# A hybrid SSM and attention layer on eight cores: first two tiles loaded whole, and another order of work in the SSD stage

**Profile.** One profiled execution on the slowest core, in us unless ns is written; L12 is line 12 of the kernel. 1 busy time (PEld: TensorE's weight loads), 2 busy tenths in 40 slices (PEclk: granted clock), 3 DMA queues, 4 the chain that ended last, 5 costly groups with the idle time before them and its releaser, 6 DMA issues.

```text
span 3846.2 us, 57686 instructions; the slowest of 8 cores (3809.6 to 3846.2 us)
## 1 busy us (share of the span) xinstructions
PE 3298.3 (86%) x19536; PEld 1843.6 (48%) x19536; DVE 1992.2 (52%) x2997; ACT 1445.5 (38%) x2315; POOL 974.4 (25%) x1016
## 2 busy tenths in 40 slices
PE   0598999999999888467777789799899999999999
PEld 0244444444444444245554455366565665646534
DVE  0466777666666655356656666411443343434327
ACT  1445555555555543234434355411221120202351
POOL 0003333323333220444544345400200000000014
PEclk9999999999999987778898899699899999999999
DMA  8412333323333422421220321155343535444335
GB/s 181 116 42 84 92 96 93 97 84 88 90 96 106 117 75 56 111 54 23 56 45 12 67 34 29 30 111 112 66 76 61 91 60 92 81 73 72 66 64 135
DMA packets 105207, 301.27 MB, mean 78 GB/s; under 512 B 12408, under 2 KB 56536, under 8 KB 101720
## 3 DMA queue, kind: packets, MB, share of 16 engines
q0 software_dynamic: 33952, 140.33, 20.6%
q1 hardware_dynamic: 70968, 157.24, 14.1%
HBM read 429.45 MB, written 8.39 MB: 114 GB/s over the span
## 4 chain that ended last, share of the span: by engine, by line
PE 65%; DVE 9%; DMA 8%; issue 8%; ACT 5%; POOL 3%; DVEq 0%; SPq 0%; ACTq 0%; POOLq 0%
PE psum L474 16%; PE psum L1696 16%; PE psum L1707 8%; PE psum L1613 6%; DMA arena<-xT 5%; PE psum L806 5%; PE psum L1873 3%; DMA arena<-x_rows 3%; PE psum L1349 2%; PE psum L413 2%; DVE arena L1064 2%; DVE arena L544 1%; POOL arena L302 1%; PE psum L489 1%; PE psum L500 1%
## 5 line engine op out<-in xcount | busy, mean ns | idle before, releaser
L474 PE MATMUL psum<-arena 128*128 128x483 bf16 x4800 | 1076.7, 378 | 6.4 <-DVE arena L318 6.4
L544 DVE SCALAR_TENSOR_TENSOR arena<-psum,arena 128x480 f32<-128x480 f32 x900 | 641.9, 713 | 378.6 <-ACT arena L514 348.8
L474 PEld LDWEIGHTS psum<-arena 128*128 128x128 bf16 x4800 | 470.4, 100 | 504.1 <-issue 38.7
L1696 PE MATMUL psum<-arena 128*128 128x344 bf16 x4224 | 625.7, 310 | 12.1 <-DVE arena L1769 12.0
L1696 PEld LDWEIGHTS psum<-arena 128*128 128x128 bf16 x4224 | 411.0, 97 | 226.5 <-issue 20.6
L514 ACT ACTIVATE arena<-psum,arena 128x480 f32<-128x480 f32 x300 | 224.3, 748 | 438.2 <-PE psum L474 438.2
L806 PE MATMUL psum<-arena 128*128 128x345 bf16 (+1 forms) x1920 | 329.3, 329 | 14.7 <-DVE arena L1064 13.0
L1707 PE MATMUL psum<-arena 128*128 128x512 bf16 x1408 | 315.4, 384 | 10.0 <-DVE arena L1778 5.8
L1726 ACT ACTIVATE arena<-psum,arena 128x1026 f32<-128x1026 f32 x88 | 106.2, 1207 | 565.3 <-PE psum L1696 565.3
L1747 DVE SCALAR_TENSOR_TENSOR arena<-psum,arena 128x1026 f32<-128x1026 f32 x88 | 113.2, 1286 | 335.3 <-ACT arena L1726 335.3
L806 PEld LDWEIGHTS psum<-arena 128*128 128x128 bf16 x1920 | 198.0, 104 | 131.8 <-issue 20.8
(11 more groups left out here) (216 smaller groups left out, 4003.3 us busy)
## 6 DMA issues: line engine op xcount, KB each, us to landing
arena<-x_rows SPq DMA_DIRECT2D x120, 484.0 KB
arena<-xT SPq DMA_DIRECT2D x240, 241.5 KB, 4.4
arena<-w_up POOLq DMA_DIRECT2D x88, 512.0 KB, 5.1
arena<-w_down POOLq DMA_DIRECT2D x32, 704.0 KB, 6.8
arena<-w_ssd POOLq DMA_DIRECT2D x40, 512.0 KB, 7.5
arena<-w_out POOLq DMA_DIRECT2D x16, 1024.0 KB, 8.6
arena<-w_qk POOLq DMA_DIRECT2D x20, 512.0 KB, 5.2
arena<-xT SPq DMA_DIRECT2D x48, 171.0 KB, 2.9
```

The lines of the kernel that those rows point to most:

```text
L474: i_ = pe.h.matmul(out=ps_pj[c % 4][:, 0:NC], lhsT=Wp[:, i, k, :], rhs=xn[ti % 3][:, k, :], start=k == 0, stop=k == 15)
L544: ve.h.scalar_tensor_tensor(out=acc1[c % 4][:, :], in0=ps_pj[c % 4][:, k:k + TL], scalar=cw[:, cblk, k:k + 1], in1=acc1[c % 4][:, :], op0= ...
L1696: i_ = pe.h.matmul(out=bank(F % 2 * 3 + tt)[:, 0:344], lhsT=wup[F % 5][:, k, :], rhs=xn2[:, k, 342 * tt:342 * tt + 344], start=k == 0, sto ...
```

**Timings so far.**

- median of 3 runs: 3836.77 us
- the profiled execution's own time: 3847.23 us
- its span (slowest core, core 5): 3846.2 us
- spans of the eight cores: 3809.6 to 3846.2 us
- TensorE busy: 3298.3 us, 86%
- VectorE, ScalarE, GpSimd busy: 1992.2, 1445.5, 974.4 us
- moved by DMA in the first slice (96 us): 181 GB/s
- TensorE busy in 0 to 140 us: 10.93 us
- TensorE, VectorE, ScalarE busy in 1750 to 1800 us (SSD): 41.22, 33.21, 21.19 us of 50

**Reference program.**

```python
a_in = _rmsnorm(h, attn_norm_g[i])
z, xbc, dt_raw, q, k, v = jnp.split(a_in @ w_in[i], [o1, o2, o3, o4, o5], axis=-1)
xbc = jax.nn.silu(_causal_dwconv(xbc, conv_w[i], conv_b[i]))
xs, bm, cm = jnp.split(xbc, ...)
dt = jax.nn.softplus(dt_raw + dt_bias[i])
y = _ssd(xs_h, dt, a_neg, bm, cm) + d_skip * xs_h     # chunked scan, state carried
y = y * jax.nn.silu(z)
y_ssm = _rmsnorm(y by groups of 512, ssm_norm_g)
y_att = _swa_sinks(qh, kh, vh, sinks[i])
h = h + concat([y_ssm, y_att]) @ w_out[i]
h = h + (jax.nn.silu(g_ff) * u_ff) @ w_down[i]        # causal conv over three tokens on g_ff, u_ff
h = h + jax.nn.sigmoid(_rmsnorm(h, ple_norm_g) @ w_ple_gate) * _rmsnorm(p @ w_ple_proj, ple_post_g)
```

**Modification.** Prefix: tiles 0 and 1 are each loaded whole, in four transfers, into memory that is not used yet (tile 1's lies in the place of the last weight blocks, whose loads wait until it has been read). Their norms are computed from the same data: ScalarE squares each slice of 128 channels, TensorE sums over partitions with a matrix of ones, ScalarE takes Ln and Exp on the full width. The four B blocks are loaded one by one and tile 0's are computed before tile 1's. TensorE waits for each scaled slice by itself. The small dt chain moves one place later. SSD: the three decay matmuls of a step and their exponentials, two of which ran in the next step, all run at the end of their own step, between the z units; the Ln/Exp of the gated norm moves ahead of the z SiLUs; the dt results move to another PSUM bank, and two waits of the chunk output go with it; one state update on VectorE moves behind a convolution.

```diff
-    blk = lambda c: (c % 2, c // 2) if c < 40 else divmod(c, 20)
+    blk = lambda c: divmod(c, 4) if c < 8 else (c % 2, c // 2) if c < 40 else divmod(c, 20)
...
+    raw = [ar.at(XN_OFF + 32 * NC, [128, 16, NC], F32)[0], ar.at(WP_OFF + 12 * 4096, [128, 16, NC], F32)[0]]
...
     def pool_prefix():
         po.h.dma_start(out=Wdt[:, :, :], in_=w_dt[:, :, :]).then_inc(s_w[0].sem, 16)
-        po.h.dma_start(out=Wp[:, 0:4, :, :], in_=w_pre[:, 0:4, :, :]).then_inc(s_w[1].sem, 16)
+        for i in range(4):
+            po.h.dma_start(out=Wp[:, i, :, :], in_=w_pre[:, i, :, :]).then_inc(s_wb[i].sem, 16)
+            for q in range(4):
+                po.wait_ge(s_raw[0][q], 16)
         for j in range(8):
+            if j == 4:
+                po.wait_ge(v_xn, 32)
...
     def sp_prefix():
-        for ti in range(NTI):
+        for t in range(2):
+            for q in range(4):
+                sy.h.dma_start(out=raw[t][:, 4 * q:4 * q + 4, :], in_=xT[:, 4 * q:4 * q + 4, t * TL:t * TL + NC]).then_inc(s_raw[t][q].sem, 16)
...
+        for ti in range(2, NTI):
...
+    def act_sq0(ti):
+
+        for k in range(16):
+            n = 16 * ti + k
+            ac.wait_ge(s_raw[ti][k // 4], 16)
+            ac.wait_ge(p_q0, n - 2)
+            ac.h.activation(out=sq0[n % 3][:, :], in_=raw[ti][:, k, :], func=AF.Square).then_inc(a_q0.sem, 1)
+        ac.wait_ge(p_q0, 16 * (ti + 1))
+        ac.wait_ge(v_xn, 16 * ti)
+        ac.h.activation(out=rstdb[:, :], in_=ps_rb(ti)[:, 0:NC], func=AF.Ln, scale=1.0 / D, bias=EPS).then_inc(a_l0.sem, 1)
+        ac.wait_ge(a_l0, ti + 1)
+        ac.h.activation(out=rstdb[:, :], in_=rstdb[:, :], func=AF.Exp, scale=-0.5).then_inc(a_rb.sem, 1)
+
+    def pe_sq0(ti):
+        for k in range(16):
+            n = 16 * ti + k
+            pe.wait_ge(a_q0, n + 1)
+            pe.h.matmul(out=ps_rb(ti)[:, 0:NC], lhsT=ones[:, :], rhs=sq0[n % 3][:, :], start=k == 0, stop=k == 15).then_inc(p_q0.sem, 1)
...
         for c in range(NB + 2):
+            if c == 4:
+                act_sq0(1)
...
-    b_dt = bank(5)
+    b_dt = bank(4)
...
     def pe_dt(tt):
         xm_ready(tt)
-        pe.wait_ge(v_ytk, 3 * (tt - 1))
+        pe.wait_ge(a_e, 6 * tt)
...
         pe.wait_ge(v_ytk, C)
-        pe.wait_ge(v_tk, min(T + 2, 3))
-        pe.wait_ge(a_dcb, min(T + 2, 3))
...
             if chunks:
                 pe_chunk_in(T - 1, 0)
-                pe_seg(T - 1, 1)
             U(1)
             if chunks:
                 pe_chunk_in(T - 1, 1)
-                pe_seg(T - 1, 2)
...
             U(7)
             if chunks:
                 pe_chunk_state(T - 1, 2)
+            if T < 12:
+                pe_seg(T, 0)
             U(8)
             if chunks:
                 pe_yt(T - 1, 0)
+            if T < 12:
+                pe_seg(T, 1)
             U(9)
             if chunks:
                 pe_yt(T - 1, 1)
             if T < 12:
-                pe_seg(T, 0)
+                pe_seg(T, 2)
...
                 act_silum(T, 4)
+            if T >= 2:
+                act_rg(T - 2)
             if chunks:
                 act_sbf(T - 1, 2)
             if P:
                 act_zsilu(T, 0)
                 act_silum(T, 5)
                 act_zsilu(T, 1)
+            if P:
+                act_seg(T, 0)
                 act_zsilu(T, 2)
+                act_seg(T, 1)
                 act_zsilu(T, 3)
+                act_seg(T, 2)
             if chunks and T % 3 and T < 12:
                 act_sbf(T, 0)
-            if T >= 2:
-                act_rg(T - 2)
-            if P:
-                act_seg(T, 0)
...
                 dve_chunk_out(T - 1, 0)
-                dve_state2(T - 1, 0)
             if T < 2:
                 dve_xm(T + 1, range(3, 5))
             if P:
                 dve_tapm(T, 3)
             if chunks:
+                dve_state2(T - 1, 0)
```

More of the change, by code:

```diff
@@ L190, in dve_setup @@
         ve.wait_ge(v_setup, V_SETUP)
+    WP_OFF = ar.top
     Wp = ar.alloc([128, 20, 16, 128], BF16)
@@ L217, in build_nc @@
     s_w = [sem(f"wpre_loaded{i}") for i in range(10)]
+    s_wb = [s_w[1]] + [sem(f"wpre_b_loaded{i}") for i in range(1, 4)]
     s_msk = sem("msk_loaded")
@@ L228, in build_nc @@
                                     sem("dve_state"))
-    blk = lambda c: (c % 2, c // 2) if c < 40 else divmod(c, 20)
-    cidx = lambda ti, i: 2 * i + ti if ti < 2 else 20 * ti + i
-    n_bt = lambda ti, i: 1 + (2 * i + ti if ti < 2 else 4 * ti + i)
+    blk = lambda c: divmod(c, 4) if c < 8 else (c % 2, c // 2) if c < 40 else divmod(c, 20)
+    cidx = lambda ti, i: 4 * ti + i if ti < 2 and i < 4 else 2 * i + ti if ti < 2 else 20 * ti + i
+    n_bt = lambda ti, i: 1 + 4 * ti + i
     n_xs = lambda ti, b: 1 + (2 * b + ti if ti < 2 else 16 * ti + b)
@@ L236, in build_nc @@
     cblk_of = lambda i: (16 + i) if i < 4 else (i - 4)
+    raw = [ar.at(XN_OFF + 32 * NC, [128, 16, NC], F32)[0], ar.at(WP_OFF + 12 * 4096, [128, 16, NC], F32)[0]]
+    s_raw = [[sem(f"raw{t}_loaded{q}") for q in range(4)] for t in range(2)]
+    a_q0, p_q0, a_l0 = sem("act_square0"), sem("pe_sumsq0"), sem("act_rstdln0")
     KSEQ = (0, 7, 1, 8, 2, 9, 3, 10, 4, 11, 5, 12, 6, 13, 14, 15)
+    sq0 = [ar.alloc([128, NC], BF16) for _ in range(3)]
     v_xn_of = lambda ti: 16 * min(ti, 2) + KD1 * max(ti - 2, 0)
@@ L244, in xslot @@
         if k < KD1:
-            n = KD1 * ti + k
+            n = KD1 * (ti - 2) + k
             return xd[n % 3], s_xd[n % 3], n // 3 + 1
-        n = (16 - KD1) * ti + k - KD1
+        n = (16 - KD1) * (ti - 2) + k - KD1
         return xp[n % 3], s_xp[n % 3], n // 3 + 1
@@ L252, in xfreed @@
         width, k0 = (KD1, 0) if k < KD1 else (16 - KD1, KD1)
-        n = width * ti + k - k0 - 3
+        n = width * (ti - 2) + k - k0 - 3
         if n < 0:
             return v_xn, 0
-        t3, k3 = n // width, n % width + k0
-        if t3 < 2:
-            return v_xn, 16 * t3 + KSEQ.index(k3) + 1
+        t3, k3 = n // width + 2, n % width + k0
         if k < KD1:
@@ L312, in dve_xn @@
     def dve_xn(ti, k):
-        buf, s_x, n = xslot(ti, k)
         ve.wait_ge(a_rb, ti + 1)
-        ve.wait_ge(s_x, 16 * n)
+        if ti < 2:
+            src = raw[ti][:, k, :]
+            ve.wait_ge(v_xn, 16 * ti)
+        else:
+            buf, s_x, n = xslot(ti, k)
+            src = buf[:, :]
+            ve.wait_ge(s_x, 16 * n)
         if ti >= 3:
             ve.wait_ge(p_pj, cidx(ti - 3, 19) + 1)
-        ve.h.scalar_tensor_tensor(out=xn[ti % 3][:, k, :], in0=buf[:, :], scalar=vec[:, V_GA + k:V_GA + k + 1],
+        ve.h.scalar_tensor_tensor(out=xn[ti % 3][:, k, :], in0=src, scalar=vec[:, V_GA + k:V_GA + k + 1],
                                   in1=rstdb[:, :], op0=ALU.mult, op1=ALU.mult).then_inc(v_xn.sem, 1)
@@ L329, in sp_prefix @@
     def sp_prefix():
-        for ti in range(NTI):
+        for t in range(2):
+            for q in range(4):
+                sy.h.dma_start(out=raw[t][:, 4 * q:4 * q + 4, :], in_=xT[:, 4 * q:4 * q + 4, t * TL:t * TL + NC]).then_inc(s_raw[t][q].sem, 16)
+            sy.wait_ge(v_dt, 3 * (t - 1) + 1)
+            sy.h.dma_start(out=mskt[:, :], in_=msk[:, t * TL + 3:t * TL + NC]).then_inc(s_msk.sem, 16)
+        for ti in range(2, NTI):
             s0, m = ti * TL, ti - NTI + 2
@@ L349, in build_nc @@
     XMT = ((0, 504, 126), (504, 342, 86), (846, 342, 86))
-    rows_of = lambda ti: 8 * ti + 8 * max(ti - NTI + 2, 0)
-    mrows_of = lambda m: 8 * (NTI - 1 + 2 * m) if m < 2 else 8 * (NTI + 2)
+    rows_of = lambda ti: 8 * (ti - 2) + 8 * max(ti - NTI + 2, 0)
+    mrows_of = lambda m: 8 * (NTI - 3 + 2 * m) if m < 2 else 8 * NTI
     def mrow(m, c):
@@ L363, in act_rows @@
         ac.h.activation(out=xr[H % 3][0:rows, :], in_=xr[H % 3][0:rows, :], func=AF.Square, accum_out=dst).then_inc(a_sq.sem, 1)
+    def act_sq0(ti):
[14 more added lines that the diff above has]
+            pe.h.matmul(out=ps_rb(ti)[:, 0:NC], lhsT=ones[:, :], rhs=sq0[n % 3][:, :], start=k == 0, stop=k == 15).then_inc(p_q0.sem, 1)
     def act_front(ti, f):
+        tn = ti - 2
         if f < 8:
-            ac.wait_ge(v_ss, ti)
+            ac.wait_ge(v_ss, tn)
             act_rows(rows_of(ti) + f, RC, ss8[0:RC, f // 2, f % 2:f % 2 + 1])
         elif f == 9:
-            ac.wait_ge(v_ss, ti + 1)
-            ac.wait_ge(p_rb, ti)
+            ac.wait_ge(v_ss, tn + 1)
+            ac.wait_ge(p_rb, tn)
             ac.h.activation(out=rs4[0:RC, :], in_=ss4[0:RC, :], func=AF.Ln, scale=1.0 / D, bias=EPS).then_inc(a_rln.sem, 1)
-            ac.wait_ge(a_rln, ti + 1)
+            ac.wait_ge(a_rln, tn + 1)
             ac.h.activation(out=rs4[0:RC, :], in_=rs4[0:RC, :], func=AF.Exp, scale=-0.5).then_inc(a_rs.sem, 1)
         elif f == 10:
-            ac.wait_ge(p_rb, ti + 1)
+            ac.wait_ge(p_rb, tn + 1)
             ac.wait_ge(g_xn, g_xn_of(ti))
@@ L379, in act_front @@
             ac.h.activation(out=rstdb[:, :], in_=ps_rb(ti)[:, 0:NC], func=AF.Copy).then_inc(a_rb.sem, 1)
-        elif f == 18:
```

(84 more changed lines are left out.)

**Effect.** Faster: a run takes 6.2% less time than it did.

The changed kernel takes 0.9378 of the time of the kernel before, with a 95% interval of 0.9338 to 0.9419. Of 3837 us that is 239 us less, about 3598 us (3595.80 and 3599.92 us were measured). Some executions of both kernels had a whole die at a lower clock and took longer; they are left out of every comparison here.

The account below looks back on a forecast made before the run. The prediction took the start, where TensorE waits for data, and the SSD stage to bound the change: 3837 - 85 (start) - 88 (SSD waits) + 20 (table loads) - 5 (decay table) = 3679 us, given as 3680, between 3645 and 3735.

Parts of the forecast that it names:

- The start: Kernel start, where TensorE waits for data: five projection blocks done at about 80 us instead of about 169, 85 us less.
- The SSD stage: SSD stage: 88 us saved from waits and slow units, 20 us charged for table loads, 5 us gained at the decay table.
- The step that named the wait: SSD, 11 tiles: TensorE waits 69.9 us before the last output transposes, behind ScalarE's late Ln/Exp and VectorE's four scalings.
- The charge of 20 us for table loads: SSD, ScalarE: interleaving exponentials with SiLUs adds about six table loads of 1.28 us per tile; 20 us of them charged.
- The term for the decay table: SSD: the 20.0 us TensorE waited for the decay table is mostly behind VectorE's late transfers; 5 us goes.
- the two priced stretches: The start, where TensorE waits for data (85 us less), and the SSD stage (88 and 5 less, 20 more).

Follow-up runs that it names:

- the full move: The kernel before with only the dt chain moved: dt matmuls, their Exp/Ln and VectorE's scan one block later, decay matmul two; ratio 0.9762, 91 us less.

**Why the prediction was right in direction and too small.**

The forecast was 3680 us, 157 us less, between 3645 and 3735 us. The measured time is 3598 us, 239 us less: faster, as forecast, but 47 us under the low end of the range.

The gain has three parts, each measured alone. With the whole loads of the first two tiles and their new norms alone the kernel took 68 us less. With the dt chain of the prefix stage moved alone it took 91 us less. With the SSD stage's new order alone it took 80 us less. Together that is 239 us. The main cause of the miss is a term that the sum did not have: the place of the dt chain, those 91 us.

**The missing term.** The sum held a start and an SSD term and put the move of the dt chain (its matmuls and scan by one block, its decay matmul by two) at nothing, without a reason. Yet it decides something in every tile. The small dt projection of the next tile needs all its sixteen scaled slices, and GpSimd finished the last of them 3 to 5 us after TensorE had come there; two blocks later TensorE stood again, 2.1 us, for VectorE's scan. In the ten tiles with the wait for GpSimd the dt matmuls then took 4.8 to 5.4 us instead of 3.4. The block behind the second wait took 5.1 us instead of 3.5 in some tiles only. From tile 3 to tile 12 of the core with the longest span these come to 4.25 + 2.08 + 1.61 + 0.37 = 8.3 us per tile on average, the last being two slow blocks in nine tiles. The tile got 8.2 us shorter (88.3 to 80.1 us). As a new wait of 0.7 us for the decay table came in as well, some 0.6 us of this came from elsewhere. One block of other work, 3.5 us, in front of the dt matmuls hides most of the wait for GpSimd: with the dt chain moved and nothing else it fell from 41.9 to 10.8 us, the kernel took 0.9762 of the time before, and the tiles 81.2 us. With the new loads alone and the dt chain in its old place the tiles still took 88.6 us. TensorE's waits in the prefix would have shown it: 41.9 us for GpSimd in ten waits and 29.8 us for VectorE in fifteen stood in the trace of before.

**The start, 85 us forecast, 68 measured alone.** The mechanism held: whole loads of the first two tiles take the place of the chain through rings of three. Tile 0 was close to the forecast (first block done at 44.9 us, 45 forecast; the first four at 59.9, 57 forecast). What tile 1 costs was undersized. Its squares stand in ScalarE's list behind block 3, the dt chain's functions and the decay table of tile 0, with four table loads of 1.28 us between 57.4 and 64.8 us, and so began at 65.8 us and not at 57; they then waited 3.5 us for the last quarter of tile 1's data, at 75.3. Five blocks were done at 91.9 us instead of 80. For the kernel before, the forecast named 169 us as the end of five blocks; the fifth ended at 165.4 us, and its 85 us are right only with this number.

**The SSD stage, 73 us forecast, 80 measured alone.** The forecast took 88 us for one wait per step and the slow unit behind it, charged 20 us for added table loads, and gave 5 us for the decay table. The step that named the wait held: the gated norm's Ln and Exp, at the end of ScalarE's step, held up VectorE's scalings and so the last output transposes. Moving these two instructions alone, with the decay matmuls in their old places, gave 82 us, and the wait fell from 69.9 to 3.0 us. The slow first unit behind this wait went with it: 4.16 us at a granted clock of 0.63 (1815 to 1820 us of the kernel before), 2.52 us in the step shown after. The charge of 20 us for table loads was too much for the total: with all of the SSD part the units took 9.6 us longer than with the norm moved alone, and 4.9 us came back between them and attention. The term for the decay table held neither way: with all of the SSD part its waits went altogether, 20.8 us and not 5, but 24.5 us of other waits for ScalarE came in.

The Trainium skill, "ScalarE: Activation LUTs", section "What ACT_TABLE_LOAD costs", gives about 1283 ns for a table load, and a drain that makes it 2.66 us for each switch. The first figure agrees with all loads here (mean 1283 ns). The second isn't seen in the kernel after: a SiLU's load started at 1613.01 us and the SiLU itself at 1614.30, 1.29 us later, right behind two exponentials.

**The range.** Its low end was put 35 us under the forecast, as if the two priced stretches were the whole change. A hunk that had not been priced should either have had a row or have widened the range.

**What to carry to other kernels.**

Price every hunk of a diff, the small ones too: look up each instruction that moves in the table of waits, since on engines that run in order a move by one place can hide a wait that comes back in every tile. A wait costs more than its idle time where the matmuls behind it run slower, here some 2 us on top of 6.3 per tile. And what an engine computes for another one belongs in its list as soon as its inputs are there, ahead of work that nobody waits for: two instructions moved so gave as much as the whole rearranged stage.

**What the runs showed that was not expected.**

Whether the matmuls behind a wait run slower does not follow from the length of the wait alone. In the prefix stage of the kernel before, on the core with the longest span, TensorE stood 2.1 to 2.4 us for VectorE's scan in twelve tiles. The next block of sixteen matmuls took 5.13 us in three of them (granted clock 0.69 from 602 to 606 us, so partly at the lower level of 1.2 GHz) and 3.47 us in nine. On core 6 it was slow in five of thirteen. Behind the waits of 3.1 to 5.2 us for GpSimd the sixteen dt matmuls were slow in ten tiles of ten, and on core 6, behind 2.3 to 3.5 us, in seven of ten. With the whole dt chain only one block later the wait for the scan was 0.96 us in ten tiles, and the block behind it was never slow. That run still kept the tile time of the full move, 81.2 us: the second block of the decay matmul trades the 0.96 us for a wait of 0.7 us for the decay table.

In the profile of the kernel before, cores 4 and 5 ran the end of the prefix at a granted clock of 0.81 of full speed while TensorE was busy without a break. The window of core 5 (us, busy us of TensorE, of its weight loads, of VectorE, ScalarE and GpSimd, then the granted clock, the DMA share and GB/s):

```profile
1440.00:1480.00 40.00, 40.00 (x188) 19.20 (x187) 22.51 (x34) 16.26 (x28) 1.04 (x1) 0.81 0.04 13
```

Cores 6 and 7 of the same die had 1.00 in 1440 to 1480 us, and so had core 1 of the other die, which was busy for all of these 40 us. From its last dt matmuls to its last projection core 5 took 100.0 us and core 6 88.4. So some 12 us of what core 5 spent in this stage are put down to the lower clock, by this comparison of cores, and not to the old order of work: the two profiled spans differ by 251 us, the measured times by 239. The Trainium skill, "TensorE: Matmul & The Clock Gate", section "Seeing it yourself", tells of a third state at 13/16 of full clock that a peak-current limit gives to a whole die. The 0.81 agrees with the size, but here only two of the die's four cores had it. How often it comes in other executions wasn't measured.
